# The o, wv, pa and out projections as whole fp32 products

### What does this kernel compute?

```python
z = einsum('bnd,de->bne', h, w_in)                      # q, k, v, o, gates, u, vb, ga, gb
fwd, bwd = mLSTM scans over q, k, v with the gates      # 4 heads, chunks of 128
y_a = _rmsnorm(h_a, head_g) * sigmoid(o_raw)            # o: 1024 -> 1024
y_b = gelu(u_raw) * (w_sp @ _rmsnorm(gelu(vb_raw)) + b_sp)
merged = sigmoid(ga_raw) * (y_a @ w_pa) + sigmoid(gb_raw) * (y_b @ w_pb)
x = x + g1 * (merged @ w_out)
x = x + g2 * swiglu(modulate(rmsnorm(x)))
return rmsnorm(x)
```

### What was edited?

The four projections o, wv, pa and out go the "whole" way. Their units are no longer cast and subtracted, nor are hown, T, yT and mT; TensorE reads raw units and undivided operands, and a unit's slot is free when its matmuls are done.

```diff
-WHOLE = ("wq", "vb", "u", "gb", "ga", "pb")
+WHOLE = ("wq", "vb", "u", "gb", "ga", "o", "pb", "wv", "pa", "out")
...
-                    sp.wait_ge(s["used"], after(("wv", 7)))
+                    sp.wait_ge(*taken(("wv", 7)))
...
-            pe.wait_ge(s["hT_made"], 1)
             project_whole("u", 0, 2, h_whole)
...
-            project("o", 0, 0, h_own)
+            project_whole("o", 0, 0, h_whole)
...
-            project("o", 1, 1, h_own)
+            project_whole("o", 1, 1, h_whole)
...
                     un = ("wv", 2 * h + ui)
-                    pe.wait_ge(*taken(un))
+                    pe.wait_ge(*arrived(un))
                     for kk in range(4):
                         k = 4 * ui + kk
-                        if h == 0:
-                            pe.wait_ge(s["A_lo_made"], k + 1)
-                        i = three(dst, [x[:, k, h * P:(h + 1) * P] for x in (A_hi, A_lo)],
-                                  [x[:, kk * DV:(kk + 1) * DV] for x in parts(un)], k, k == 0, k == KT - 1)
-                    i.then_inc(s["used"], 1)
+                        if h == 0 and k > 4:
+                            pe.wait_ge(s["A_made"], k + 1)
+                        i = mm(dst, T[:, k, h * P:(h + 1) * P], raw_of(un)[:, kk * DV:(kk + 1) * DV],
+                               start=(k == 0), stop=(k == KT - 1))
+                    i.then_inc(made[PLACE[un][0]], 1)
...
             def project_rows(kind, rows, half, bank, act):
...
-                        i = three(B[bank][:, :], [x[:, k, :] for x in act], [x[:, at] for x in parts(un)], k,
-                                  k == 0, k == KT - 1)
-                    i.then_inc(s["used"], 1)
+                        i = mm(B[bank][:, :], act[:, k, :], raw_of(un)[:, kk * HALF:(kk + 1) * HALF],
+                               start=(k == 0), stop=(k == KT - 1))
+                    i.then_inc(made[PLACE[un][0]], 1)
...
@@ ScalarE
-            nc.scalar.copy(hT_hi[:, :, :], hown[:, :, PAD:PAD + L]).then_inc(s["hT_hi_made"], 1)
...
                 nc.scalar.copy(S[:, c, :], B[4 + c % 4][:, :]).then_inc(s["S_out"], 1)
-                if 3 <= c < 7:
-                    high(("o", c - 3))
-
-            high_of("o", 4, 4)
...
-            high_of("wv", 0, 2)
-            for d in range(KT):
-                if d == KT - 1:
-                    high(("wv", 2))
-                act.wait_ge(s["A_made"], d + 1)
-                nc.scalar.copy(A_hi[:, d, :], T[:, d, :]).then_inc(s["A_hi_made"], 1)
...
-            split_half(s["yaT_done"], 0, 2, yT_hi, s["yaT_hi"])
-            high_rows("pa", 1)
+            turned(s["yaT_done"], 0, 2, yT, s["yaT_made"])
...
@@ VectorE
-            dve.wait_ge(s["hT_hi_made"], 1)
-            v.tensor_sub(hT_lo[:, :, :], hown[:, :, PAD:PAD + L], hT_hi[:, :, :].bitcast(F32)).then_inc(s["hT_made"], 1)
...
-            low_of("o", 0, 8)
+
             ada_tiles(ADA_SCORES)
...
-            def mixed_low(d):
-                dve.wait_ge(s["A_hi_made"], d + 1)
-                v.tensor_sub(A_lo[:, d, :], T[:, d, :], A_hi[:, d, :].bitcast(F32)).then_inc(s["A_lo_made"], 1)
...
-            low_rows("pa", 0)
             head_rows(2)
-            split_low(s["yaT_hi"], 0, 2, yT_hi, yT_lo, s["yaT_made"])
-            low_rows("pa", 1)
             head_rows(3)
```

More of the change, by code:

```diff
@@ L226, in build_program @@
     ya = sb_at("ya", [P, D], r1)
-    yT_hi = sb_at("yT_hi", [P, KT, P], r1 + 4096, F32R)
-    yT_lo = sb_at("yT_lo", [P, KT, P], r1 + 8192, F32R)
+    yT = sb_at("yT", [P, KT, P], r1 + 4096)
     mg = sb_at("mg", [P, D], r1 + 12288)
-    mT_hi = sb_at("mT_hi", [P, KT, P], r1 + 16384, F32R)
-    mT_lo = sb_at("mT_lo", [P, KT, P], r1 + 20480, F32R)
+    mT = sb_at("mT", [P, KT, P], r1 + 16384)
     x2 = sb_at("x2", [P, D], r1 + 24576)
@@ L248, in build_program @@
     hts = place(2 * KT * P * 4)
-    hT_hi = sb_at("hT_hi", [P, KT, P], hts, F32R)
-    hT_lo = sb_at("hT_lo", [P, KT, P], hts + KT * P * 4, F32R)
     xo = sb_at("xo_t", [P, D], hts)
@@ L284, in build_program @@
     so = sb_at("so", [P, D], c0 + 32768)
-    A_hi = sb_at("A_hi", [P, KT, HALF], c0, F32R)
-    A_lo = sb_at("A_lo", [P, KT, HALF], c0 + 16384, F32R)
     T = sb_at("T", [P, KT, HALF], c0 + 16384)
@@ L358, in build_program @@
         ones_set wg_hi first_dve silu_c silu_ct hi_made used xa_hi_made sq_made sq_used acc_made rss_done rss_read
-        r_made own_sq a1_made b1_made b_hi b_made hown_made hT_hi_made hT_made k_done k_evac shifted
+        r_made own_sq a1_made b1_made b_hi b_made hown_made k_done k_evac shifted
         shifted_c conv_made conv_c_made k_silu k_silu_c gT_made gates_done gates_out neg_made ln_steps lf_made
@@ L364, in build_program @@
         P_ready gelu_vb gelu_u vss vr_arg vr_sqrt vbn_made sv_done yb_made ybT_done ybT_made
-        gb_sig gb_used ga_sig o_sig ph_done T_made A_made A_hi_made A_lo_made den_made d_made dB_done uB_out rsd_made
+        gb_sig gb_used ga_sig o_sig ph_done T_made A_made den_made d_made dB_done uB_out rsd_made
         rsB_done T_set T_sum
-        y_sq yr_sqrt ya_made yaT_done yaT_hi yaT_made mg_made mT_done mT_hi_made mT_made x2_made x2_sq
+        y_sq yr_sqrt ya_made yaT_done yaT_made mg_made mT_done mT_made x2_made x2_sq
         x2r_arg x2r_sqrt xn2_made x2T_done h2f_made h2_hi h2_made dgr_made gB_done gB_out sa_made f_made
@@ L447, in _ @@
                 if un == ("ada", ADA_LAST[0]):
-                    sp.wait_ge(s["used"], after(("o", 7)))
+                    sp.wait_ge(*taken(("o", 7)))
                     sp.dma_start(xo[:, :], xo_d).then_inc(s["xo_in"], 16)
@@ L473, in three @@
                 return i
-            def project(kind, half, bank, act):
-                for ui in range(4):
-                    un = (kind, 4 * half + ui)
-                    pe.wait_ge(*taken(un))
[L480 to L484, removed]
-                    i.then_inc(s["used"], 1)
             def project_whole(kind, half, bank, act, units=range(4)):
@@ L627, in _ @@
                 i.then_inc(made[PLACE[un][0]], 1)
-            h_own, h_whole = (hT_hi, hT_lo), hown[:, :, PAD:PAD + L]
+            h_whole = hown[:, :, PAD:PAD + L]
             pe.wait_ge(s["k_evac"], KJOBS * len(KCH))
@@ L820, in project_rows @@
                     un = (kind, 4 * half + ui)
-                    pe.wait_ge(*taken(un))
+                    pe.wait_ge(*arrived(un))
                     for kk in range(2):
                         k = 2 * ui + kk
-                        at = slice(kk * HALF, (kk + 1) * HALF)
-                        i = three(B[bank][:, :], [x[:, k, :] for x in act], [x[:, at] for x in parts(un)], k,
-                                  k == 0, k == KT - 1)
-                    i.then_inc(s["used"], 1)
-            y_a, m_own = (yT_hi, yT_lo), (mT_hi, mT_lo)
+                        i = mm(B[bank][:, :], act[:, k, :], raw_of(un)[:, kk * HALF:(kk + 1) * HALF],
+                               start=(k == 0), stop=(k == KT - 1))
+                    i.then_inc(made[PLACE[un][0]], 1)
             pe.wait_ge(s["yaT_made"], 1)
-            project_rows("pa", 0, 0, 0, y_a)
+            project_rows("pa", 0, 0, 0, yT)
             pe.wait_ge(s["ya_made"], HEADS)
             transposed_half(ya, 1, 3, s["yaT_done"])
-            project_rows("pa", 0, 1, 1, y_a)
+            project_rows("pa", 0, 1, 1, yT)
             pe.wait_ge(s["yaT_made"], 2)
             for half in range(2):
-                project_rows("pa", 1, half, half, y_a)
+                project_rows("pa", 1, half, half, yT)
             pe.wait_ge(s["mg_made"], 1)
@@ L842, in _ @@
             pe.wait_ge(s["mT_made"], 1)
-            project_rows("out", 0, 0, 4, m_own)
+            project_rows("out", 0, 0, 4, mT)
             pe.wait_ge(s["mg_made"], 2)
             transposed_half(mg, 1, 3, s["mT_done"])
-            project_rows("out", 0, 1, 5, m_own)
+            project_rows("out", 0, 1, 5, mT)
             pe.wait_ge(s["mT_made"], 2)
             for half in range(2):
-                project_rows("out", 1, half, 4 + half, m_own)
+                project_rows("out", 1, half, 4 + half, mT)
             gate_rows(1, 2)
@@ L924, in high @@
                     nc.scalar.copy(whi[n % NSPLIT][:, :], raw_of(un)[:, :]).then_inc(s["hi_made"], 1)
-            def high_rows(kind, n):
-                high(*[(kind, i) for i in BY_ROWS[2 * n:2 * n + 2]])
             def high_of(kind, first, n):
@@ L1003, in _ @@
             root_of(2)
-            act.wait_ge(s["hown_made"], 1)
-            nc.scalar.copy(hT_hi[:, :, :], hown[:, :, PAD:PAD + L]).then_inc(s["hT_hi_made"], 1)
             for m in range(HEADS):
@@ L1146, in gate_out @@
                     nc.scalar.copy(dst[:, half * HALF:(half + 1) * HALF], B[bank + half][:, :]).then_inc(s["gB_out"], 1)
-            high_of("wv", 3, 3)
             def head_root(h):
-                act.wait_ge(s["used"], after(("wv", 2 * h + 1)))
+                act.wait_ge(*taken(("wv", 2 * h + 1)))
                 if h:
@@ L1160, in _, with turned @@
```

(31 more changed lines are left out.)

### What did one profiled run look like?

How to read it: one execution, slowest core, us unless ns; L and a number is a source line. 1 busy time by engine, 2 the same in 40 slices (tenths; PEclk the granted TensorE clock), 3 DMA queues, 4 the chain that set the end, 5 groups by cost and what they waited for, 6 DMA issues and landing times.

```text
span 483.3 us, 6721 instructions; the slowest of 8 cores (473.9 to 483.3 us)
## 1 busy us (share of the span) xinstructions
PE 425.5 (88%) x1950; PEld 314.3 (65%) x1950; DVE 362.9 (75%) x612; ACT 251.9 (52%) x388; POOL 30.2 (6%) x20
## 2 busy tenths in 40 slices
PE   2679799698899999989799699997987799999992
PEld 0259678688874444673545588877765688888871
DVE  1055431989967898478689998899786799999984
ACT  1073703425522566663095722269565488778772
POOL 0000000000000000000044544100000000000000
PEclk9999999798799999999999889999899699999998
DMA  7987283387079699999829137948999789999951
GB/s 209 314 268 233 78 263 118 108 265 245 18 216 300 210 261 337 323 326 289 328 69 370 71 101 226 302 169 262 301 338 312 266 257 312 339 344 314 341 226 43
DMA packets 33301, 116.87 MB, mean 242 GB/s; under 512 B 3953, under 2 KB 4209, under 8 KB 33266
## 3 DMA queue, kind: packets, MB, share of 16 engines
q1 hardware_dynamic: 33266, 116.45, 74.1%
HBM read 115.91 MB, written 0.52 MB: 241 GB/s over the span
## 4 chain that ended last, share of the span: by engine, by line
PE 55%; DVE 19%; DMA 11%; issue 7%; ACT 5%; SPq 1%; DVEq 1%; ACTq 0%
PE bank L472 40%; DMA raw<-wts 9%; PE bank L494 6%; DVE junk L1298 3%; DMA early<-wts 3%; PE bank L626 2%; DVE t L1664 2%; DVE wlo L1275 2%; DVE xa_lo L1318 2%; ACT xa_hi L959 1%; ACT whi L924 1%; PE bank L722 1%; PE bank L512 1%; DVE acc L1338 1%; DVE T L1674 1%
## 5 line engine op out<-in xcount | busy, mean ns | idle before, releaser
L924 ACT CAST whi<-raw 128x1024 fp32r<-128x1024 f32 x108 | 112.0, 1052 | 49.2 <-PE bank L472 25.8
L1275 DVE TENSOR_TENSOR wlo<-raw,whi 128x1024 fp32r<-128x1024 f32 x102 | 123.8, 1243 | 17.0 <-ACT whi L924 15.4
L494 PE MATMUL bank<-raw,hown 128*128 128x512 f32 x128 | 56.1, 594 | 0.4 <-DMA raw<-wts 0.4
L1298 DVE SCALAR_TENSOR_TENSOR junk<-raw,cBx 128x1024 bf16<-128x1024 f32 x32 | 43.6, 1390 | 11.3 <-DMA raw<-wts 11.2
L472 PE MATMUL bank<-xa_hi,whi 128*128 128x396 f32 (+2 forms) x128 | 44.0, 344 | 5.1 <-DVE gT L1358 5.1
L494 PEld LDWEIGHTS bank<-raw,hown 128*128 128x128 f32 x128 | 24.0, 190 | 29.9 <-issue 29.9
L472 PE MATMUL bank<-xa_lo,whi 128*128 128x396 f32 (+2 forms) x128 | 42.7, 334 | 0.0
L472 PE MATMUL bank<-xa_hi,wlo 128*128 128x396 f32 (+2 forms) x128 | 42.6, 332 | 0.0
L472 PE MATMUL bank<-whi,h2T_hi 128*128 128x512 f32 x88 | 35.7, 405 | 2.5 <-DVE h2T_lo L1796 2.5
L472 PE MATMUL bank<-P_hi,whi 128*128 128x512 f32 x80 | 32.6, 408 | 4.2 <-DVE T L1693 4.2
L472 PE MATMUL bank<-wlo,h2T_hi 128*128 128x512 f32 x88 | 35.4, 402 | 0.0
(11 more groups left out here) (305 smaller groups left out, 804.8 us busy)
## 6 DMA issues: line engine op xcount, KB each, us to landing
raw<-wts SPq DMA_DIRECT2D x188, 512.0 KB, 7.2
raw<-xnat SPq DMA_DIRECT2D x10, 512.0 KB, 8.0
raw<-xtc SPq DMA_DIRECT2D x8, 396.0 KB, 15.2
early<-wts SPq DMA_DIRECT2D x6, 512.0 KB, 15.1
gain<-gains SPq DMA_DIRECT2D x3, 512.0 KB, 8.8
raw<-xtc SPq DMA_DIRECT2D x4, 264.0 KB, 2.7
raw<-xtc SPq DMA_DIRECT2D x2, 512.0 KB, 5.8
hown<-xot SPq DMA_DIRECT2D x1, 528.0 KB, 17.5
```

The source lines that it names most:

```text
L494: i = mm(B[bank][:, :], act[:, k, :], raw_of(un)[:, kk * HALF:(kk + 1) * HALF], start=(k == 0), stop=(k == KT - 1))
L924: nc.scalar.copy(whi[n % NSPLIT][:, :], raw_of(un)[:, :]).then_inc(s["hi_made"], 1)
L1275: v.tensor_sub(lo[:, :], raw_of(un)[:, :], hi[:, :].bitcast(F32)).then_inc(made[PLACE[un][0]], 1)
L1298: v.scalar_tensor_tensor(products(), raw_of(un)[:, :], 1.0, cBx[:, :], ALU.mult, ALU.mult, accum_out=mod[:, n:n + 1]).then_inc(done, 1)
```

### How long did it take before?

| | us |
|---|---|
| median of 3 runs | 483.14 (482.56 to 492.81) |
| profiled execution | 484.85 |
| its span, core 3 (slowest) | 483.3 |
| spans of the 8 cores | 473.9 to 483.3 |
| mean granted TensorE clock, core 3 | 0.953 |
| TensorE / VectorE / ScalarE busy | 425.5 / 362.9 / 251.9 |

### What was predicted before the run?

Prediction: weight loads alternating with VectorE bound the o stage, TensorE from 276 us on; 483.1 + 6 (later denominators) - 0.5 (wv, pa, out) - 0.5 (hown's halves) = 488 us, slower by 1%, range 482.5 to 493.

### What happened to the run time?

Run time went up by 3.0%.

The change makes the kernel slower: ratio to the kernel before 1.0299, 95% interval 1.0246 to 1.0351, with 496.32 and 498.36 us for the two executions compared, against 482.56 to 483.14 us.

The account below looks back on a forecast made before the run.

Parts of the forecast that it names:

- What bounds the stage, and which wait is new: o stage: weight loads alternate with VectorE; o4 to o7 now hold four of six slots until TensorE's second half of o.
- The size of that stall: o stage: denominators read near 241.5 us instead of 235.66, +6 us.
- the start of TensorE's second half of o: o stage: first half ends near 216.4 us instead of 218.66, so the second starts near 228 instead of 230.22.
- the arrival of the tiles: Six of eight modulation tiles issued from about 229.8 us on: 3 us to first landing, 1.6 us for each further unit.
- That nearly all is carried to the end: After the denominators VectorE and TensorE alternate with hardly a gap until 276.49 us, so nearly all of +6 us stays.
- The stage of wv, pa and out near -0.5 us: 322 to 361 us: 5.3 us more matmuls for pa and out, against removed waits and reduced clock; net -0.5 us.
- The 0.5 us for the cast and the subtraction of hown: Work on hown's halves that goes away: -0.5 us.
- the same sum: Whole kernel: 483.1 + 6 - 0.5 - 0.5 = 488 us.

### Why was the prediction wrong?

The main cause of the outcome is the o part alone: whole o holds four of the six slots of the load ring (with its units o4 to o7) until TensorE's second half of o, and the modulation tiles that VectorE must read ahead of the denominators wait behind them. With o alone made whole in the kernel before, the ratio was 1.0294; with o alone divided again in the changed kernel, 0.9986; with everything whole but the eight modulation tiles loaded ahead of o4, cores 0 to 3 took 472.8 to 476.4 us instead of 489.4 to 494.3.

- What bounds the stage, and which wait is new: right. The prediction said that the slots of o4 to o7, left at the split before, would be held until the second half of o, and that the denominators behind the eight tiles would be late. The DMA queue waited 13.1 us in one piece for TensorE where its waits for the subtractions were 3.5 us at most.
- The size of that stall is the step that failed: the denominators were forecast 6 us later, and came 11 to 15 us later on the same core. Two cores that begin the scores at the same time, 202.0 us, show by how much the term was too small: they were read at 235.66 us on core 3 before and at 247.8 on core 1 after, 12 us later, where 241.5 was forecast.
- Of the 6 us that were missed, 1.5 are the start of TensorE's second half of o, forecast near 228 us and 229.50 on core 1. The prediction let the first half end one unit after o3's arrival, at 216.4. But TensorE was the limit there: the whole first half took 7.03 us right behind scores that ended at 211.1, and the denominators' matmuls began at 217.94.
- The other 4 to 5 us are the arrival of the tiles. Forecast were 13.5 us from the start of the second half to the reading of the denominators; they were 17.6 on core 0 (225.18 to 242.74) and 18.3 on core 1. The prediction added 3 us to the first landing and 1.6 us for each further one, the rate of a full queue. The 3 us were right (3.1 on core 0), but the six tiles issued between 227.2 and 233.6 us were read at 230.5, 233.0, 235.2, 238.4, 240.4 and 241.6 us, about 2.2 us apart. Core 0's DMA moved 233 GB/s from 227 to 236 us and 338 from 236 to 247. In the 14.2 us from the first issue to the sixth landing it averaged 289 GB/s, which makes 4.1 MB, and the six tiles are 3.1 MB: the rest belongs to units issued behind them. The first tile took 3.1 us from issue to landing and the sixth 7.8: the sum joined the landing time of an empty queue to the spacing of a full one. That this sharing stretched the spacing is read from the trace; no run varied it.
- The term that was left out: the clock. TensorE's idle 14.3 us on core 0 brought its granted clock to 0.60 in the stretch from 233 to 247 us (0.50, the 1.2 GHz level, from 236 to 247), where it had been 1.00 before, and the eight TensorE records of line 703 behind the wait took 6.74 us of the chain instead of 3.69. On core 3, the slowest before, they had already taken 5.38 us, at a granted clock of 0.50 for 3.4 us. From the denominators to the last T sum the cores need 23.7 us after and 21.7 to 22.8 before, so the term is worth 1 to 2 us, and about 1.2 us against the slowest core before. The Trainium skill, "TensorE: Matmul & The Clock Gate", section "What's actually happening", says that the throttled state is the default and activity releases it; the trace agrees, 0.50 from 236 to 247 us while TensorE was idle and 1.00 from 253 to 280 us, when it worked again. With the wait filled by 12 us of idle matmuls the eight records took 3.69 us on two of four cores, and the total did not change by more than its interval (1.0292, 1.0222 to 1.0362), so this term is seen in the stage but not shown in the total.
- That nearly all is carried to the end: right. From the last T sum to T complete both kernels take 63.8 to 64.8 us.
- The stage of wv, pa and out near -0.5 us, in spite of 5.3 us more of matmuls: right in size. It takes 44.7 to 44.8 us instead of 43.8 to 45.2, and with o divided again these parts together measured 0.9986 (0.9948 to 1.0025). TensorE was idle for 5.1 to 5.9 us of this stage before and never after; these waits paid for the longer products.
- The 0.5 us for the cast and the subtraction of hown, which went away, was not seen; no run measured it.

With +12 for the reading of the denominators (247.8 against 235.66), +1.2 for the clock and about 0 for the rest, the same sum gives 496.4 us; measured were 496.32 and 498.36. That it comes so near is in part luck: core against core of the two traces, the spans grew by anything from 7 to 16 us.

### What carries over to other kernels?

A step that copies or splits a loaded tile is also what frees the tile's buffer. Before it is dropped, look in the order of the load queue for what stands behind that tile, and in the order of the consumer for when it gets to it: here four units of whole weights held back, by up to 13.1 us, tiles that a different engine needed first. Put loads in the order in which they are consumed; with that alone the loss was gone here. And price a restarted load queue and the consumer's clock after an idle stretch by themselves: the last tile that is waited for shares the queue with what was issued behind it.

### What was not expected of the hardware?

A load queue whose slots came free one by one, 1.7 to 2.0 us apart, moved 233 GB/s in its first 9 us on a core that had 330 GB/s with the ring full, and its first six units of 512 KB were read about 2.2 us apart. Eight 128x512 fp32 records took 6.74 us at the low clock and 3.69 at the full one. TensorE's granted clock dropped during a wait of 14 us on all four cores read. Shorter waits did it too: behind waits of 2.75 and 3.23 us on two cores of the kernel before, and with the idle matmuls behind waits of 2.76 and 2.68 us on two cores, but not behind 2.52 and 2.06 us on the other two.
